# Six places for the up tiles' activations, two remainders moved to VectorE, and 32 of 48 modulation sums moved into the mixer

### What does this kernel compute?

```python
cond = silu(c)
for l in range(2):                                   # first block, two layers
    mod = cond @ ada_w[l] + ada_b[l]                 # 6 x 1024 values
    shift_m, scale_m, gate_m, shift_f, scale_f, gate_f = split(mod, 6)
    h = rms_norm(x, g) * (1 + scale_m) + shift_m
    ...                                              # q, k, v, two attentions, gates: "the mixer"
    x = x + gate_m * y
    h = rms_norm(x, g2) * (1 + scale_f) + shift_f
    x = x + gate_f * (square(relu(h @ w_up)) @ w_down)
...
def peer(h, w_pq, sub_keys, expert_u, expert_v):     # second block, 16384 experts
    s = einsum('thpd,hpkd->thpk', (h @ w_pq), sub_keys)
    sv, si = top_k(s, 16)                            # 8 heads x 2 halves: "routing"
    best, pos = top_k(sums of pairs of sv, 16); eidx = pairs of si at pos
    g = softmax(best)
    act = gelu(einsum('thkd,td->thk', expert_u[eidx], x))
    return einsum('thk,thkd->td', g * act, expert_v[eidx])
```

### Which lines change?

Three parts. (1) The set-up stage sums 16 tiles of the first modulation instead of 48 (shift_m and scale_m). The other 32 are loaded on GpSimd's queue into a single place in the mixer of layer 0 and summed on VectorE, one at the end of every odd half from half 1 to half 63. (2) In the routing stage the activations of the up tiles get six places with a semaphore each instead of two, the stores and loads of SyncE's queue move by one tile, and the softmax's exponential goes ahead of the last two Gelus. (3) In the spreading the remainders of 16 up tiles go from GpSimd to VectorE, between the one-hot matrices.

```diff
+SOON = 2 * KB                                   # KB = 8
 def mix_stage(...):
+        late_sums = 6 * KB - SOON if layer == 0 else 0
         def _(pool):
+            if late_sums:
+                pool.dma_start(V.late_row[:, :], M.cond_rows[0]).then_inc(M.late_here[1], 16)
+            for n in range(late_sums):
+                if n:
+                    pool.wait_ge(late_used, n)
+                pool.dma_start(V.late[:, :], d["w_ada"][SOON + n]).then_inc(M.late_here[0], 16)
...
         def _(dve):
+            def late_sum(n):
+                if n == 0:
+                    dve.wait_ge(M.late_here[1], 16)
+                dve.wait_ge(M.late_here[0], 16 * (n + 1))
+                dve.tensor_tensor_reduce(V.late[:, :], V.late[:, :], V.late_row[:, :], 1.0, 0.0, ALU.mult,
+                                         ALU.add, accum_out=M.mod[:, SOON + n, 0:1]).then_inc(late_used, 1)
...
             for j in range(HALVES + 1):
...
+                if odd and done < late_sums:
+                    late_sum(done)
+                    done += 1
 def setup_stage(...):
-    SUMS = 48
+    SUMS = SOON
 def peer_places(...):
-    Q.early_act = at("early_act", 153, 2, DENSE)
+    Q.early_act = at("early_act", 153, KEPT, DENSE)
-AHEAD = 4
+AHEAD, KEPT = 4, 6
 def route_stage(...):                           # sync
-                if j >= 9:
-                    keep(j - 9)
+                if j >= 8:
+                    keep(j - 8)
...
-            for e in range(H2 - 9, EARLY_ROUTE):
-                if e + 8 < EARLY_ROUTE:
-                    load_u(e + 8)
+            for e in range(H2 - 8, EARLY_ROUTE):
+                if e + 7 < EARLY_ROUTE:
+                    load_u(e + 7)
                 keep(e)
...                                              # scalar
-                if e >= 2:
-                    act.wait_ge(M.early_kept[e % 2], 16 * (e // 2))
+                if e >= KEPT:
+                    act.wait_ge(M.early_kept[e % KEPT], 16 * (e // KEPT))
...
             for e in range(H2 - BEHIND + 1, EARLY_ROUTE):
+                if e == EARLY_ROUTE - 2:
+                    act.wait_ge(levelled, 1)
+                    act.activation(Q.best[:, :, :, :], Q.best[:, :, :, :], ACT.Exp).then_inc(exped, 1)
                 activate(e)
                 if e + 3 < EARLY_ROUTE:
                     high_u(e + 3)
-            act.wait_ge(levelled, 1)
-            act.activation(Q.best[:, :, :, :], Q.best[:, :, :, :], ACT.Exp).then_inc(exped, 1)
 def spread_stage(...):
         def _(dve):
+            def low(e):
+                dve.wait_ge(u_high, e + 1)
+                dve.tensor_tensor(Q.u[:, LO, e % 4], Q.raw_u[:, e % 4], Q.u[:, HI, e % 4],
+                                  ALU.subtract).then_inc(u_low, 1)
             for q in range(2 * TURNS):
+                if q in (2, 4, 6):
+                    low(q // 2 - 1)
+                if q % (2 * EACH) == 5:
+                    low(q // (2 * EACH) + 3)
...
-        def _(pool):
-            for e in range(len(tiles)):
-                pool.wait_ge(u_high, e + 1)
-                pool.tensor_tensor(Q.u[:, LO, e % 4], Q.raw_u[:, e % 4], Q.u[:, HI, e % 4],
-                                   ALU.subtract).then_inc(u_low, 1)
+            for e in range(EARLY_SPREAD + 3, len(tiles)):
+                low(e)
```

More of the change, by code:

```diff
@@ L195, in mix_places @@
                                                               ("bv", 12, (TB, 3 * P))))
+    V.late_row, V.late = at("mix_late_row", 92 * K, D), at("mix_late", 96 * K, D)
     V.mask = at("mix_mask", 118 * K, TB, W_B, dt=BF16)
@@ L223, in mix_stage @@
               "ob_low", "mask_here", "opened", "oa_high", "oa_low", "mixed", "y_high", "y_ready", "sq_made", "sq_added",
-              "act_done", "dve_done"])
+              "late_used", "act_done", "dve_done"])
     with stage(nc, *names) as (block, *sems):
@@ L230, in mix_stage @@
          ob_low, mask_here, opened, oa_high, oa_low, mixed, y_high, y_ready, sq_made, sq_added,
-         act_done, dve_done) = sems[RAWS:]
+         late_used, act_done, dve_done) = sems[RAWS:]
+        late_sums = 6 * KB - SOON if layer == 0 else 0
         freed = (freed_even, freed_odd)
@@ L834, in head_norm @@
                                   ALU.mult).then_inc(o_normed, 1)
+            def late_sum(n):
[4 more added lines that the diff above has]
+                                         ALU.add, accum_out=M.mod[:, SOON + n, 0:1]).then_inc(late_used, 1)
+                if n == late_sums - 1:
+                    dve.wait_ge(late_used, late_sums)
+                    at, wide = COLS["ada_b"]
+                    step(dve.tensor_tensor(M.mod[:, SOON:wide, 0], M.mod[:, SOON:wide, 0], M.cols[:, at + SOON:at + wide],
+                                           ALU.add))
             for i in range(SLOTS_W):
                 low(i)
+            done = 0
             for j in range(HALVES + 1):
@@ L1355, in _ @@
             step(dve.tensor_copy(M.gate_bias[:, :], col("gate_bias")))
-            step(dve.tensor_tensor(M.mod[:, :, 0], M.mod[:, :, 0], col("ada_b"), ALU.add))
+            n = 6 * KB if layer else SOON
+            step(dve.tensor_tensor(M.mod[:, 0:n, 0], M.mod[:, 0:n, 0], col("ada_b")[:, 0:n], ALU.add))
             step(dve.tensor_tensor(M.subln[:, :], col("subln"), col("lam_init")[:, 1:2], ALU.mult))
@@ L2536, in keep @@
                 sp.wait_ge(opened, e + 1)
-                sp.dma_start(early_dram[e], Q.early_act[:, e % 2]).then_inc(M.early_kept[e % 2], 16)
+                sp.dma_start(early_dram[e], Q.early_act[:, e % KEPT]).then_inc(M.early_kept[e % KEPT], 16)
             for j in range(H2):
@@ L2652, in activate @@
                 act.wait_ge(u_done, e + 1)
-                if e >= 2:
-                    act.wait_ge(M.early_kept[e % 2], 16 * (e // 2))
-                act.activation(Q.early_act[:, e % 2], bank(M.ps, 6 + e % 2, DENSE), ACT.Gelu).then_inc(opened, 1)
+                if e >= KEPT:
+                    act.wait_ge(M.early_kept[e % KEPT], 16 * (e // KEPT))
+                act.activation(Q.early_act[:, e % KEPT], bank(M.ps, 6 + e % 2, DENSE), ACT.Gelu).then_inc(opened, 1)
             act.copy(Q.ident[:, :], M.ident[:, :]).then_inc(ident_ready, 1)
@@ L2799, in _ @@
                                       ALU.is_equal, ALU.mult).then_inc(hots, 1)
-        @block.gpsimd
-        def _(pool):
-            for e in range(len(tiles)):
-                pool.wait_ge(u_high, e + 1)
-                pool.tensor_tensor(Q.u[:, LO, e % 4], Q.raw_u[:, e % 4], Q.u[:, HI, e % 4],
-                                   ALU.subtract).then_inc(u_low, 1)
+            for e in range(EARLY_SPREAD + 3, len(tiles)):
+                low(e)
         @block.tensor
@@ L2843, in activate @@
                 if e >= 2:
-                    act.wait_ge(M.early_kept[e % 2], 16 * ((EARLY_ROUTE + e) // 2))
+                    was = EARLY_ROUTE + e - 2
+                    act.wait_ge(M.early_kept[was % KEPT], 16 * (was // KEPT + 1))
                 act.activation(Q.late_act[e % 2], bank(M.ps, 6 + e % 2, DENSE), ACT.Gelu).then_inc(opened, 1)
@@ L2848, in _ @@
                 high(e)
-            for n in range(2):
-                act.wait_ge(M.early_kept[n], 8 * EARLY_ROUTE)
+            for n in range(KEPT):
+                act.wait_ge(M.early_kept[n], 16 * (EARLY_ROUTE // KEPT))
             for q in range(2 * TURNS):
@@ L2878, in keep @@
                 sp.wait_ge(opened, e + 1)
-                sp.dma_start(early_dram[EARLY_ROUTE + e], Q.late_act[e % 2]).then_inc(M.early_kept[e % 2], 16)
+                sp.dma_start(early_dram[EARLY_ROUTE + e], Q.late_act[e % 2]).then_inc(
+                    M.early_kept[(EARLY_ROUTE + e) % KEPT], 16)
             for e in range(4):
@@ L2947, in _ @@
                 sp.wait_ge(M.kept[side], 16 * (DENSE // P))
-                sp.wait_ge(M.early_kept[side], 8 * len(EARLY))
+            for n in range(KEPT):
+                sp.wait_ge(M.early_kept[n], 16 * (len(EARLY) // KEPT))
             load_weights(0)
@@ L3186, in build @@
         M.kept = [ctx.enter_context(nc.semaphore(f"kept_{n}")) for n in ("even", "odd")]
-        M.early_kept = [ctx.enter_context(nc.semaphore(f"early_kept_{n}")) for n in ("even", "odd")]
+        M.early_kept = [ctx.enter_context(nc.semaphore(f"early_kept{n}")) for n in range(KEPT)]
+        M.late_here = [ctx.enter_context(nc.semaphore(f"late_here{j}")) for j in range(2)]
         M.rows_here = [ctx.enter_context(nc.semaphore(f"rows_here{j}")) for j in range(4)]
```

### What does the profiler show before the change?

The page is one execution under the profiler, slowest core; times in us unless marked ns, Lnnn a source line. Parts: engine busy times, 40 slices in busy tenths (PEclk is TensorE's granted clock), DMA queues, the critical chain, the costliest instruction groups (busy, mean ns, idle before and its releaser), DMA issues. The chain is left out here.

```text
span 4340.4 us, 50463 instructions
## 1 busy us (share of the span) xinstructions
PE 3666.9 (84%) x17647; PEld 3051.9 (70%) x17647; DVE 2655.0 (61%) x5119; ACT 1494.1 (34%) x2571; POOL 577.0 (13%) x496
## 2 busy tenths in 40 slices
PE   0688899699958888996898887968778799999999
PEld 0466777588846667875686755657678688888887
DVE  6555533467645654245774746539969477777777
ACT  1344434233234443333232333432133233333332
POOL 0000000100000000001001210033221122223223
PEclk9899999899979999998999988989889899999999
DMA  7211112154412111214442200022237788888887
GB/s 305 78 39 52 41 62 78 55 208 169 145 40 73 35 44 53 81 54 170 163 167 80 77 23 5 17 76 92 73 105 188 254 298 315 316 300 303 299 319 262
DMA packets 270024, 598.18 MB, mean 138 GB/s; under 512 B 117232, under 2 KB 145648, under 8 KB 267248
## 3 DMA queue, kind: packets, MB, share of 16 engines
q1 hardware_dynamic: 218688, 409.25, 27.0%
q0 software_dynamic: 51120, 186.14, 12.0%
HBM read 558.63 MB, written 36.70 MB: 137 GB/s over the span
## 5 line engine op out<-in xcount | busy, mean ns | idle before, releaser
L313 PE MATMUL ps<-mix_w,mix_h 128*128 128x384 f32 (+1 forms) x2304 | 536.8, 383 | 94.6 <-DVE mix_w L726 74.6
L313 PEld LDWEIGHTS ps<-mix_w,mix_h 128*128 128x128 f32 x2304 | 423.8, 196 | 201.1 <-DVE mix_w L726 80.8
L2996 PE MATMUL ps<-peer_v,peer_coef 128*128 128x512 f32 x2304 | 542.4, 391 | 9.5 <-DVE peer_coef L3111 9.5
L2996 PEld LDWEIGHTS ps<-peer_v,peer_coef 128*128 128x128 f32 x2304 | 432.4, 188 | 96.9 <-issue 9.8
L1085 PE MATMUL ps<-mix_h,mlp_u 128*128 128x512 f32 x1536 | 360.7, 396 | 87.0 <-DVEq L1181 87.0
L2985 PE MATMUL ps<-peer_h,peer_u 128*128 128x384 f32 x2208 | 401.5, 336 | 19.3 <-PEq L102 19.3
L2985 PEld LDWEIGHTS ps<-peer_h,peer_u 128*128 128x128 f32 x2208 | 389.4, 189 | 26.6 <-issue 19.6
L1085 PEld LDWEIGHTS ps<-mix_h,mlp_u 128*128 128x128 f32 x1536 | 293.2, 192 | 153.4 <-DVEq L1181 91.5
L1096 PE MATMUL ps<-mlp_coef,mlp_v 128*128 128x512 f32 x1536 | 355.5, 393 | 19.8 <-DVEq L1192 19.8
L726 DVE TENSOR_TENSOR mix_w<-mix_raw,mix_w 128x1024 fp32r<-128x1024 f32 (+1 forms) x164 | 185.3, 1146 | 277.9 <-ACT mix_w L526 277.4
L1096 PEld LDWEIGHTS ps<-mlp_coef,mlp_v 128*128 128x128 f32 x1536 | 291.4, 190 | 81.6 <-DVEq L1192 20.7
(11 more groups left out here) (519 smaller groups left out, 6419.8 us busy)
## 6 DMA issues: line engine op xcount, KB each, us to landing
peer_raw_v<-in_v_tiles SPq DMA_DIRECT2D x128, 512.0 KB, 9.0
peer_raw_u<-in_u_tiles SPq DMA_DIRECT2D x104, 512.0 KB, 9.8
mlp_tiles<-in_w_ada POOLq DMA_DIRECT2D x96, 512.0 KB, 4.6
mix_raw<-in_w_rest SPq DMA_DIRECT2D x68, 512.0 KB, 3.5
mlp_raw_u<-in_w_up SPq DMA_DIRECT2D x64, 512.0 KB, 9.0
mlp_raw_v<-in_w_down SPq DMA_DIRECT2D x16, 2048.0 KB, 7.9
set_ring<-in_w_ada SPq DMA_DIRECT2D x48, 512.0 KB, 9.0
mix_raw<-in_w_a SPq DMA_DIRECT2D x48, 512.0 KB, 4.1
```

Of the source, the lines that this page charges most:

```text
L313: last = pe.matmul(proj(u, n_cols), M.H[:, x, k, b * P:(b + 1) * P], V.w[:, y, i % SLOTS_W, k % 2 * n_cols:(k % 2 + 1) * n_cols], start=k ...
L2996: last = pe.matmul(bank(M.ps, 2 * b + half), Q.coef[:, x, t % 4, b * P:(b + 1) * P], Q.v[:, y, t % 4, half * BANK:(half + 1) * BANK], star ...
```

### How fast was the old version?

| what | value |
|---|---|
| time, median of 3 runs | 4339.72 us (4338.6 to 4341.05) |
| the profiled execution | 4342.04 us, span 4340.4 us |
| PE, PEld, DVE, ACT, POOL busy | 84%, 70%, 61%, 34%, 13% |
| set-up stage | 0 to 97.2 us; first sum at 27.35 us |
| first mixer, 160 to 200 us | PE busy 36.81 us, 163 matmuls; DVE busy 22.88 us |
| first mixer, 300 to 400 us | PE busy 86.63 us, DVE 60.98 us |
| idle PE ahead of L313 (both mixers) | 94.6 us, 74.6 us of it ended by DVE mix_w L726 |
| modulation tiles loaded from GpSimd's queue in the MLP (mlp_tiles, 512 KB) | 4.6 us from issue to landing |
| routing, 3020 to 3140 us | DVE busy 115.1 of 120 us, its last top-k work at about 3142.4 us |
| routing, starts of the Gelus | 3101.65, 3110.02, 3119.26, 3127.62, 3135.89, 3145.14, 3154.01, 3155.34, 3161.80, 3165.96, 3170.12, 3174.28, 3178.44 us |
| spreading, 3200 to 3340 us | DVE busy 140.0 of 140 us, PE 118.4 us |
| spreading, L2838 waits for DMA peer_raw_u | 32.4 us in 6 waits |
| first matmul of the experts stage | 3398.76 us |

### What was predicted before the run?

Each changed stage had its own limit: DMA feed in the set-up, store waits in the routing, VectorE in the spreading, mostly waits for VectorE in the mixer. 4340 - 41 - 32 - 10 + 10 = 4267 us, range 4247 to 4289 us.

### Faster or slower?

Change in run time: -0.92%.

The change takes 4301.22 us (4295.34 to 4303.16, 4 runs), beside 4339.16 us for the kernel before: a ratio of 0.9908, 95% interval 0.9894 to 0.9923. It is 38 us faster, about half of the 73 us forecast, and outside the range of 4247 to 4289 us. The profiled execution took 4295.34 us (span 4293.7 us), the quickest of the four.

| stretch | before us | after us | gain | forecast |
|---|---|---|---|---|
| start to the mixer's first matmul | 146.5 | 103.0 | 43.5 | 41 |
| first mixer, to its first gate unit | 458.9 | 470.5 | -11.6 | -10 |
| from there to the first routing matmul | 2289.4 | 2289.6 | -0.2 | 0 |
| routing, to the first one-hot product | 293.7 | 259.5 | 34.2 | 32 |
| spreading, first to last one-hot comparison (L2793, after L2833) | 183.4 | 203.6 | -20.2 | +10 |

What follows compares the result with a forecast made beforehand.

Steps and rivals of the forecast that it cites:

- forecast 10 us shorter: Spreading: net gain of 10 us, from 31 us of overlaps less 17 us of subtractions and 4 us of waiting.
- GpSimd's subtraction blocks VectorE's scalar products: Spreading: 15 overlaps slow four one-hot products from 1.11 to 3.26 us, about 31 us; subtractions on VectorE cost 17 us.
- "I charge 4 us": Spreading: VectorE now also waits behind ScalarE's cast, which waited 32.4 us for loads before; charged at 4 us.
- Set-up, 41 us forecast: Set-up: DMA feeds one tile per 1.27 us, so 32 tiles fewer end it 41 us earlier, all on the path.
- Mixer, 10 us of cost forecast: First mixer: 32 sums of 1.15 us add 37 us to VectorE, about 60% busy; 10 us charged in all.
- the feared slower kernel: Mixer: every late sum holds VectorE, and through it TensorE, 32 x 5.75 = 184 us, about 4441 us; slower: chance 0.03.
- Routing, 32 us forecast: Routing: Gelus freed of store waits come 4.16 us apart, up tiles end near 3148 us, not 3178; gain 32 us.

### Why was the prediction right in its direction and wrong in its size?

The main cause of the 38 us instead of 73 us: the spreading stage became 20.2 us longer (183.4 to 203.6 us), where it was forecast 10 us shorter. VectorE, the engine that sets the stage, was put behind ScalarE's cast of up tiles that come late, and within those 203.6 us it stood 31.4 us waiting for it. The same remainders placed one tile later in VectorE's order brought the stage to 172.4 us and the kernel to 4273.4 us (0.9855 of the kernel before). Moved four one-hot groups earlier they brought it to 237.3 us and 4339.2 us (0.9994), against 203.6 us and 4302.9 us (0.9908) for the change. With the remainders one tile later, all three parts together so came inside the 4247 to 4289 us that were forecast for the change.

- **GpSimd's subtraction blocks VectorE's scalar products, a gain of 31 us less 17 us for the remainders' own time: right, and a little smaller.** The scalar products are part of the making of the one-hot matrices. Four of them took 3.26 us with a subtraction of GpSimd over them and 1.11 us without; after the change none is blocked, and all 384 scalar products of the stage take 106.0 us. With the remainders put back on GpSimd they took 137.0 us, groups of 3.15 us among them, and the stage 183.6 us. The Trainium skill, in "SBUF — State Buffer", section "Who interferes with whom", says that a VectorE operation in a two-port mode, which a `tensor_scalar` can enter when its operands meet the conditions, and a GpSimd operation exclude each other for a whole instruction. The trace agrees that one blocks the other: before the change a scalar product took 0.336 us at the median and 2.49 us at most, with a subtraction of 2.4 us beside it. The stage without its waits took 172.2 us after the change and 183.4 us before it, a gain of 11.2 us where these two terms gave 14 us. Where no wait was added, two tiles of work took 28.2 us instead of 30.2 us.

- **"I charge 4 us" for VectorE waiting behind ScalarE's cast: the step that failed.** The wait measured 31.4 us within the stage. The prediction named this wait but did not work out its size, and the trace before had the evidence: ScalarE waited 32.4 us for those loads in 6 waits, up to 7.4 us each, and the remainder was to stand only five one-hot groups (8 us) behind the start of its cast. That VectorE runs ahead of ScalarE is no cushion once VectorE waits for the same cast. A closed chain then sets the time of two tiles: table write at 3227.02 us, next load issued at 3246.12 us (19.1 us), cast at 3250.94 us (4.8 us), remainder at 3252.02 us (1.1 us), next one-hot matrices at 3253.16 us (1.1 us), the three groups that the next write still lacks (4.9 us, to 3258.05 us), their product and copy, and the write at 3261.35 us (3.3 us). That is 34.3 us, where VectorE's own work is 28.2 us. Five casts in the stage came late in this way, and VectorE waited 4.7 to 6.5 us for each.

- **What made the load late** is not the traffic of the table's write. SyncE took 16.6 to 17.9 us to issue a 192 KB store behind the 4 MB write, with the load next in its program. With the loads issued on GpSimd's queue they landed in 4.5 us at the median and 8.8 us at most, beside the same writes, and the kernel took 4273.0 us. They were also issued earlier there, as soon as their place was free, and what each of the two is worth was not told apart. "DMA: Bandwidth & Descriptors" of the Trainium skill, section "Queues, rings and completion order", has each DMA engine take turns between the queues; the 8.8 us agree with that.

- **Set-up, 41 us forecast, 43.5 us measured: right.** With 32 tiles fewer, forecast at 1.27 us each, the last sum began 41.2 us earlier and the next stage 43.3 us earlier, at 53.9 us instead of 97.2 us. The other 2 us lie behind the last sum.

- **Mixer, 10 us of cost forecast, 11.6 us measured: right in size.** The 10 us were a charge and not worked out from a path, so the close agreement is in part luck. VectorE's busy time in the mixer rose from 248.2 to 284.3 us, close to the 37 us forecast. The single place hardly mattered, as the sums waited for their load only 3 times, 9.1 us in all; the feared slower kernel, in which every late sum holds VectorE for 5.75 us, did not come. Most of the cost shows as TensorE's idle time ahead of the value products, 28.3 to 37.0 us, which ScalarE's copies end; ScalarE in turn waited 94.1 us instead of 83.3 us for VectorE's row maxima. So it reached TensorE through ScalarE. Another 3 us are TensorE's own busy time, 399.4 us instead of 396.1 us for the same 2013 matmuls, at a mean granted clock of 0.94 instead of 0.95. With the set-up and mixer alone the kernel took 4317.8 us against 4342.8 us, 25 us less where the traces give 32 us.

- **Routing, 32 us forecast, 34.2 us measured: right, by another end.** The Gelus at the end of the stage came 4.16 us apart and their wait for a store went. They were forecast to end the stage, near 5 us behind VectorE's top-k work; in the trace the exponential waited 7.33 us for VectorE's top-k work instead, which ends it now. More places for activations would bring nothing further there.

### What carries over to other kernels?

Moving work onto the engine that sets a stage brings along every wait of that work. Read in the trace before how long the producer of its input waits and for what, and put the moved work behind the input by at least that long; here a whole tile's distance turned a loss of 20 us in the stage into a gain of 11 us with no other change. A small store behind a large DMA write on the same queue can hold the issuing engine's program for most of the time that the write takes, here until some 19 us after the write was issued, which landed after 21 us. Loads that others wait for can go on another queue, which was run here, or ahead of the write, which was not.

### What did the runs show of the hardware that was not expected?

SyncE needed 16.66 us to issue a 192 KB store 2.4 us after a 4 MB write was put on the same queue, and 0.53 us for the next such store, at 3246.75 us. The stall stood behind each table write, before the change, after it and in the experiments, and lasted 15.2 to 18.5 us. It ended 18.8 to 20.6 us after the write had been issued, whether the store came 0.4 us or 4.0 us behind it. So its end goes by the write and not by the store. The writes themselves took 20.7 to 22.2 us from issue to landing after the change, 21.0 us at the median. Why the issuing engine is held stays open. Loads from GpSimd's queue landed in 3.7 to 8.8 us beside the same writes.
